# A two-layer decoder step: expert rows scattered by the token tiles and read back by SyncE's queue

## The diff under test

Each token tile keeps its own modulated rows (`HN` has five buffers and no longer two). `h_d` is now the item buffer itself, 24 items of 128 rows. GpSimd scatters each tile's 4 KB rows straight to it, with ten indirect DMAs, as soon as `dest_i` is there and before the item tables are done; `slot_d`, the token numbers, the first store to `h_d` and the gathers are gone. SyncE's queue reads each item's rows back with a plain strided DMA, the first two behind the scatter and ahead of further weight units, the later ones between the weight units. VectorE's third and fourth low parts wait until the scatter has read `HN`, which overlies them. The whole of `h_d`, 128 x 24 rows of 4 KB, is zeroed near the start from a zeroed buffer of its own, on GpSimd's queue between the zeroes of `y_d` and the bias rows.

```diff
-        HN = [view(2 * SPLIT * UW, D), view(2 * SPLIT * UW + D, D)]
+        HN = [view((2 * SPLIT - 2) * UW + t * D, D) for t in range(TILES)]
...
 (SyncE, moe_loads)
+                sp.wait_ge(S("scattered"), 16 * 2 * TILES * (l + 1))
+                for j in range(2):
+                    sp.dma_start(HG[j], h_items[:, j, :]).then_inc(S(f"rows_in{j}"), 16)
                 sp.wait_ge(S("tables"), l + 1)
...
+                def rows_of(j, k):
+                    sp.wait_ge(S(f"hg_ps{j}"), (first + k) * 2 + 4)
+                    sp.dma_start(HG[j], h_items[:, bass.ds(k * 2 + (2 + j), 1), :].rearrange("p o d -> p (o d)"))\
+                        .then_inc(S(f"rows_in{j}"), 16)
...
                         load_unit(l, bass.ds(e, 1), unit, u % RAW)
+                        if upto > len(UNITS) and u in (8, 10):
+                            rows_of(u // 10, k)
...
 (GpSimd, at the start)
+            zero_h = view(8 * TOK, D)
+            nc.gpsimd.memset(zero_h, 0.0).then_inc(S("zeros"), 1)
...
-            pool.dma_start(slot_d.rearrange("(p i) o -> p (i o)", p=P), zero_i[:, :]).then_inc(S("slot_zero"), 16)
+            pool.dma_start(h_items, zero_h.rearrange("p (o d) -> p o d", o=1).to_broadcast([P, ITEMS, D])).then_inc(S("h_zero"), 16)
...
 (GpSimd, experts)
-                for t in range(TILES):
-                    pool.wait_ge(S("hn"), TILES * m + t + 1)
-                    pool.dma_start(h_d[cols(t), :], HN[t % 2][0:rows(t), :]).then_inc(S(f"h_st{t % 2}"), 16)
-                pool.wait_ge(S("slot_zero"), 16)
-                pool.wait_ge(S("tables"), l + 1)
+                pool.wait_ge(S("h_zero"), 16)
+                pool.wait_ge(S("dest_rdy"), l + 1)
                 for k in range(2):
                     for t in range(TILES):
                         R = rows(t)
-                        pool.indirect_dma_start(out=slot_d, ..., in_=tok[0:R, t:t + 1], in_offset=None).then_inc(S("scattered"), 16)
+                        pool.indirect_dma_start(out=h_d, ..., in_=HN[t][0:R, :], in_offset=None).then_inc(S("scattered"), 16)
-                pool.wait_ge(S("scattered"), 16 * 2 * TILES * (l + 1))
-                pool.dma_start(slot_i[:, :], slot_d...).then_inc(S("slots_in"), 16)
...
-                gather(0, 0)
-                gather(1, 0)
                 with pool.Fori(0, last) as k:
-                    gather(0, k + 1)
-                    gather(1, k + 1)
                     store(0, k)
                     store(1, k)
...
 (VectorE)
-                take_rows(0, first)
+                for u in range(SPLIT):
+                    if u == 2:
+                        take_rows(0, first)
+                        dve.wait_ge(S("scattered"), 16 * 2 * TILES * (l + 1))
+                    low_unit(start, u)
```

More of the change, by code:

```diff
@@ L52 @@
 assert ITEMS >= NE + (2 * TOK) // P and ITEMS % 2 == 0
-N_CONST = 5
+N_CONST = 4
 EARLY = 4
@@ L170, in trunk @@
         mod_d = dram("mod_d", (DEPTH, DEC + 1, 6 * D))
-        h_d = dram("h_d", (TOK, D))
-        slot_d = dram("slot_d", (P * ITEMS, 1), I32)
+        h_d = dram("h_d", (P * ITEMS, D))
+        h_items = h_d.rearrange("(p i) d -> p i d", i=ITEMS)
         y_d = dram("y_d", (P * ITEMS, D))
@@ L192, in trunk @@
         rotc = sb("rotc", [P, 2, TILES, P])
-        tok = sb("tok", [P, TILES], I32)
         zero_i = sb("zero_i", [P, ITEMS], I32)
@@ L205, in trunk @@
         np_i = sb("np_i", [P, DEPTH], I32)
-        slot_i = sb("slot_i", [P, ITEMS], I32)
-        slot_c = sb("slot_c", [P, 2], I32)
         dest_c = sb("dest_c", [P, 2, TILES], I32)
@@ L721, in modulated @@
                         transposes([bank[6 + g][:, q * R:(q + 1) * R] for q in range(4)],
-                                   [HN[t % 2][0:R, (4 * g + q) * P:(4 * g + q + 1) * P] for q in range(4)], "ht_ps")
+                                   [HN[t][0:R, (4 * g + q) * P:(4 * g + q + 1) * P] for q in range(4)], "ht_ps")
                     if m % 2 and t:
@@ L1333, in _ @@
             act.dma_start(rotc[:, :, :, :], A["rotc"]).then_inc(S("const_in"), 16)
-            act.dma_start(tok[:, :], A["tok"]).then_inc(S("const_in"), 16)
             act.dma_start(wr[:, :, :], A["w_router"].rearrange("(k p) e -> p k e", p=P)).then_inc(S("const_in"), 16)
@@ L1360, in _ @@
                     act.wait_ge(S("y_rdy"), 2 * TILES)
+                    act.wait_ge(S("h_zero"), 16)
                 act.dma_start(GNB, A["gn_ret_g"][0:1, hp * D:(hp + 1) * D].to_broadcast([P, D])).then_inc(S("gn_in"), 16)
@@ L1717, in _ @@
             nc.gpsimd.memset(zero_f, 0.0).then_inc(S("zeros"), 1)
-            pool.wait_ge(S("zeros"), 2)
+            zero_h = view(8 * TOK, D)
+            nc.gpsimd.memset(zero_h, 0.0).then_inc(S("zeros"), 1)
+            pool.wait_ge(S("zeros"), 3)
             pool.wait_ge(S("hn"), TILES)
@@ L1778, in experts @@
                         R = rows(t)
-                        pool.indirect_dma_start(out=slot_d, out_offset=bass.IndirectOffsetOnAxis(ap=dest_i[0:R, k, t:t + 1], axis=0),
-                                                in_=tok[0:R, t:t + 1], in_offset=None).then_inc(S("scattered"), 16)
-                pool.wait_ge(S("scattered"), 16 * 2 * TILES * (l + 1))
[L1783 to L1787, removed]
-                first, last = pairs(pool, l)
[L1790 to L1798, removed]
+                        pool.indirect_dma_start(out=h_d, out_offset=bass.IndirectOffsetOnAxis(ap=dest_i[0:R, k, t:t + 1], axis=0),
+                                                in_=HN[t][0:R, :], in_offset=None).then_inc(S("scattered"), 16)
+                pool.wait_ge(S("tables"), l + 1)
+                first, last = pairs(pool, l)
                 def store(j, k):
@@ L1865, in modulate @@
                     dve.wait_ge(S("bc_in"), 64 * m + 64)
+                    if m == 3:
+                        dve.wait_ge(S("kv_st"), 16 * 3 * TILES)
                 R = rows(t)
                 sc_, sh = (SC[:, 0, :], SC[:, 1, :]) if t == NT else SCALE_SHIFT if m else (BC[:, 0, :], BC[:, 1, :])
[L1868 to L1873, removed]
+                TT(HN[t][0:R, :], X[0:R, t, :], sc_[0:R, :], ALU.mult)
                 dve.drain()
-                TT(HN[t % 2][0:R, :], HN[t % 2][0:R, :], sh[0:R, :], ALU.add).then_inc(S("hn"), 1)
+                TT(HN[t][0:R, :], HN[t][0:R, :], sh[0:R, :], ALU.add).then_inc(S("hn"), 1)
             def low(*key):
@@ L2255, in route @@
                     D_()
-                    dve.tensor_copy(dest_i[:, k, :], r1)
+                    last = dve.tensor_copy(dest_i[:, k, :], r1)
                     D_()
+                last.then_inc(S("dest_rdy"), 1)
                 W_ = ITEMS - NE + 2
@@ L2289, in low_unit @@
                         .then_inc(S("lo_rdy"), 1)
-                first = pairs_before(dve, l)
-                for u in range(SPLIT):
-                    low_unit(first, u)
+                start = pairs_before(dve, l)
                 first, last = pairs(dve, l)
@@ L2474, in _ @@
             dve.wait_ge(S("w_step"), 1)
-            dve.wait_ge(S("zeros"), 4)
+            dve.wait_ge(S("zeros"), 5)
             for b in range(DEC):
```

## The program it belongs to

```
def grouped_moe(h, w_router, b_router, w_gate, w_up, w_down):
    logits = h @ w_router + b_router
    probs = softmax(logits)
    ...
    vals, idx = lax.top_k(jnp.where(in_grp, probs, -jnp.inf), 2)
    gates = (one_hot(idx) * (vals / vals.sum(-1))[..., None]).sum(-2)
    y = 0
    for e in range(16):
        a = silu(h @ w_gate[e]) * (h @ w_up[e])
        y = y + gates[..., e:e + 1] * (a @ w_down[e])
    return y

x = layer_norm(ALPHA * x + g2 * grouped_moe(x * (1 + sc2) + sh2, ...))
```

## Where the time went without the edit

| what | value |
|---|---|
| time, median of three runs | 2243.41 us (2242.83 to 2243.67) |
| profiled execution, its time and its span | 2239.77 us, 2238.0 us |
| TensorE busy | 1759.9 us, 79% |
| VectorE busy | 1219.9 us, 55% |
| DMA queue q1 (SyncE and ScalarE), q0 (GpSimd) | 322.26 MB, 73.53 MB |
| experts of layer 0: `tables` signalled, first transposes | 898.5 us, 931.84 us |
| experts of layer 1: last copy to `dest_i` ended, first transposes | about 1849.0 us, 1882.75 us |
| DMA traffic, expert stage of layer 0, 951 to 1175 us | 368, 393, 391, 393 GB/s in slices of 56 us |
| VectorE's first bias add, and the weight split that follows it | 94.1 us, 98.39 us |

### Profiler output for the unedited kernel

One profiled execution on the slowest core, in us unless ns is written; L12 is line 12 of the kernel. 1 busy time (PEld: TensorE's weight loads), 2 busy tenths in 40 slices (PEclk: granted clock), 3 DMA queues, 4 the chain that ended last, 5 costly groups with the idle time before them and its releaser, 6 DMA issues.

```text
span 2238.0 us, 22663 instructions
## 1 busy us (share of the span) xinstructions
PE 1759.9 (79%) x7673; PEld 1216.3 (54%) x7673; DVE 1219.9 (55%) x1772; ACT 860.2 (38%) x1033; POOL 223.7 (10%) x242
## 2 busy tenths in 40 slices
PE   3799898889898994399999079984577943999990
PEld 0555335565335763278777056662344742787870
DVE  1332353332355337398988662247723373989876
ACT  1222122222123212288786222233443022787861
POOL 0000000000000000312220200000000003121201
PEclk7799969899969995599999589966775956999995
DMA  8344184344282333399998421231001244999973
GB/s 308 143 171 172 69 295 146 126 168 172 75 301 91 128 96 113 132 368 393 391 393 327 165 76 57 63 92 62 1 1 38 68 179 142 367 393 392 393 294 124
DMA packets 199192, 418.66 MB, mean 187 GB/s; under 512 B 16909, under 2 KB 21069, under 8 KB 199094
## 3 DMA queue, kind: packets, MB, share of 16 engines
q1 hardware_dynamic: 169730, 322.26, 40.4%
q0 software_dynamic: 22128, 73.53, 8.8%
q10 hardware_dynamic: 7254, 21.85, 2.9%
HBM read 367.57 MB, written 50.03 MB: 187 GB/s over the span
## 4 chain that ended last, share of the span: by engine, by line
PE 57%; DVE 15%; DMA 12%; issue 5%; DVEq 4%; ACT 4%; POOL 1%; ACTq 1%; POOLq 0%; SPq 0%
PE bank L659 24%; PE bank L1015 18%; PE bank L643 3%; DMA RING<-in_w_in_ret 3%; DMA RING<-in_w_gate 3%; PE bank L681 2%; ACT WH L1493 2%; PE bank L917 1%; DVE RINGR L1881 1%; POOL slot_d L1779 1%; PE bank L936 1%; DVEq L2443 1%; DVE X L1940 1%; DVE X L1938 1%; ACT RINGR L1296 1%
## 5 line engine op out<-in xcount | busy, mean ns | idle before, releaser
L2288 DVE TENSOR_TENSOR WL<-RING,WH 128x2048 fp32r<-128x2048 f32 x192 | 435.8, 2289 | 72.0 <-ACT WH L1493 70.1
L659 PE MATMUL bank<-RINGR,HTH 128*128 128x512 f32 (+2 forms) x1440 | 467.7, 409 | 0.6 <-DVE HTL L1890 0.5
L1493 ACT ACTIVATE WH<-RING 128x2048 fp32r<-128x2048 f32 x192 | 364.6, 1915 | 113.6 <-PE bank L1015 89.7
L643 PE MATMUL bank<-cst,M 128*128 128x128 f32 (+3 forms) x721 | 124.9, 308 | 264.1 <-DMA M<-h_d,slot_c 81.1
L659 PEld LDWEIGHTS bank<-RINGR,HTH 128*128 128x128 f32 (+1 forms) x1440 | 249.0, 181 | 115.6 <-issue 37.1
L659 PE MATMUL bank<-RINGR,HTL 128*128 128x512 f32 (+3 forms) x720 | 288.5, 401 | 0.0
L643 PEld LDWEIGHTS bank<-cst,M 128*128 128x128 f32 (+3 forms) x721 | 99.4, 165 | 298.5 <-DMA M<-h_d,slot_c 81.3
L1881 DVE TENSOR_TENSOR RINGR<-RING,RINGR 128x2048 fp32r<-128x2048 f32 (+1 forms) x48 | 105.8, 2210 | 214.2 <-ACT RINGR L1296 187.8
L1015 PE MATMUL bank<-WH,HGH 128*128 128x512 f32 x512 | 204.2, 399 | 3.0 <-DVE HGL L2299 3.0
L1015 PE MATMUL bank<-WH,HGL 128*128 128x512 f32 x512 | 201.2, 393 | 0.0
L1015 PE MATMUL bank<-WL,HGH 128*128 128x512 f32 x512 | 200.9, 392 | 0.0
(11 more groups left out here) (293 smaller groups left out, 2414.4 us busy)
## 6 DMA issues: line engine op xcount, KB each, us to landing
RING<-in_w_gate SPq DMA_DIRECT2D x64, 1024.0 KB, 11.3
RING<-in_w_up SPq DMA_DIRECT2D x64, 1024.0 KB, 12.2
RING<-in_w_down SPq DMA_DIRECT2D x64, 1024.0 KB, 11.2
RING<-in_w_mod SPq DMA_DIRECT2D x48, 1024.0 KB, 7.5
RING<-in_w_in_ret SPq DMA_DIRECT2D x24, 1024.0 KB, 9.3
RING<-in_state_ret SPq DMA_DIRECT2D x16, 1024.0 KB, 7.9
out_ret_sample<-RING POOLq DMA_DIRECT2D x16, 1024.0 KB, 7.0
RING<-in_w_in_dsa SPq DMA_DIRECT2D x10, 1024.0 KB, 5.1
```

What stands on the lines that cost most here:

```text
L643: last = pe.transpose(d_, s_, ident[0:r, 0:r])
L659: last = pe.matmul(out, x_[:, c, :], w_[:, c, :], start=start and c == n == 0, stop=stop and c == 3 and n == 2)
L1493: act.activation(WH[:, u % SPLIT, :, :], raw(u % RAW), ACT.Copy).then_inc(S("hi_rdy"), 1)
L2288: TT(WL[:, u % SPLIT, :, :], raw(u % RAW), WH[:, u % SPLIT, :, :].bitcast(F32), ALU.subtract)\
```

## On the chip

Change in run time: +0.55%.

The changed kernel takes 2255.01 us (median of 6 runs, 2251.1 to 2259.3), beside 2243.12 us for the kernel before (median of 6 runs, 2237.47 to 2249.59). The ratio is 1.0055, with a 95% interval of 1.0035 to 1.0075: slower, by 11.9 us in the medians. The profiled execution took 2259.3 us with a span of 2257.6 us.

A forecast was written before the change was run, and what follows sets the result against it. The prediction took TensorE's wait on a chain of small DMAs to bound each expert start. It summed 2243.4 - 25 (expert starts) + 28 (retention layer), and predicted 2247 us, between 2225 and 2265.

The forecast's parts named there:

- The sum: Whole kernel: 2243.4 - 25 + 28, a few us above the time before; forecast 2247 us.
- The expert starts: Start of each layer's experts: transposes 13 us earlier in layer 0 and 12 us earlier in layer 1.
- rows of 4 KB keep pace with their issue: Expert starts: proviso that 4.3 MB of scattered rows keep up, so the scatters take about as long as before.
- the gain would last: Rest of the expert stages: same bytes at 390 GB/s, so about 25 us of gain stays.
- 7.20 us of issue ahead of the first gather: Layer 0's expert start: part of the 35.6 us stretch before the transposes, absent from the chain forecast after the change.
- The retention layer: Bias rows behind the zeroes land at 117 to 127 us, not 83; TensorE stands 20 to 30 us; 28 with clock.
- the sharing: Retention layer: the zeroes share the DMA engines with weight units of 9.2 us each; no separate size given.
- The lower clock: Retention layer: TensorE starts again at a lower clock after standing 20 to 30 us; 28 us with that.
- The way to the other side: Retention layer: zeroes run beside the weights without delaying the bias rows; only the 25 us gain is left, 2218 us.

## Review

### Why the prediction was right, and where it was not

The main cause of the slowdown: the change writes 12.6 MB of zeroes near the start of the program, and they hold TensorE up by 24.0 us in the retention layer. The faster expert starts win 25.8 us, but GpSimd's first `tensor_tensor` of each expert stage, now at the end of the stage, takes 9.2 of them back. Moved to a stretch in which the DMA queues were nearly idle, they cost next to nothing, and the kernel took 2227.65 us, 17 us less than before the change; put alone into the kernel before, they made it 18.8 us slower.

The forecast was 2247 us, between 2225 and 2265, with slower as the likeliest side; the kernel took 2255.01 us and is slower. The sum came out 8 us low, one of its steps did not hold, and another had one of two causes.

- **The expert starts.** The forecast was 13 and 12 us earlier transposes in the two layers, since the token numbers, their reading back and the gather's issue go, and ten scatters of whole rows take no longer than ten of numbers. The traces show 14.1 and 11.7 us. That rows of 4 KB keep pace with their issue held: the last scatter landed 3.28 us after it was issued.
- **That the gain would last, 25 us in all: this step failed.** Of 25.8 us won, 9.2 were lost again at the end of the stages. I took the 7.20 us of issue ahead of the first gather for a cost of the gather, which goes with it. It is the price of GpSimd's first `tensor_tensor` of the stage with the drain that the kernel puts behind it. In the changed kernel the first one stands ahead of the collection of the outputs, where everything waits for it: the gap there went from 1.25 to 7.92 us in layer 0 and from 1.26 to 5.45 in layer 1. With one small `tensor_tensor` more behind the scatters, the gaps fell to 2.20 and 2.17 us and the kernel took 2244.46 us. In layer 0 a part was made up behind it: the last store of `y` was 11.4 us late (1243.37 for 1231.93 us) and the last store of `x` 16.4 (1327.53 for 1311.09), so that 5.0 us stayed; in layer 1 it is 4.2. The Trainium skill, in "GPSIMD Engine Reference", section 2.1 (Instruction dispatch), says that the first call of a freshly loaded routine pays about 6 us that no instruction of the profile shows, and takes the figure from the gap behind a `MODIFY_POOL_CONFIG` record; the 6.7 us more in layer 0 agree with that in size, and two such records stand ahead of that `tensor_tensor`, at 1243.9 us. In layer 1 there are none, and the gap is still 4.2 us longer than before, so that what is waited for there stays open.
- **The retention layer: the size was near, and the wait that I named was one of two.** I put 28 us on it, because the bias rows would queue behind the zeroes until 117 to 127 us and VectorE would stand there. VectorE did wait for them until 122.22 us, as the wait that ended last, and the loss was 24.0 us. But the weight unit whose split into a high and a low part TensorE waits for there was late too: ScalarE started on it at 116.87 us, in the kernel before at 96.45, since the zeroes took about three quarters of the DMA traffic. With the bias rows put ahead of the zeroes the kernel still took 2248.4 us, and TensorE still lost 19.4 us at this place. Late weights alone cost most of it, and the order on the queue was worth 4.6 us; I had noted the sharing and given it no price. That the size came out so near is in part luck, as the two delays happen to end within 6 us of each other. The lower clock that I added behind the wait cost nothing more: TensorE started again below its full 2.4 GHz in both kernels, with a granted clock of 0.54 from 103 to 108 us before and of 0.66 from 127 to 132 us after. The Trainium skill, in "DMA: Bandwidth & Descriptors", section "Issuing engines are not separate DMA queues", says that transfers of different engines run on the same 16 DMA engines and interleave; the trace agrees, with 8.27 MB of the zeroes and 3.14 MB of weights moved in the same 28 us, and with 1235 packets on the queue of the zeroes and 1234 on that of the weights from 94 to 112 us.
- **The sum.** With the measured terms, the loss in the retention layer, the two gains and the two parts taken back, it is 24.0 - 14.1 - 11.7 + 5.0 + 4.2 = +7.4 us; the medians differ by 11.9, and the interval of the ratio begins at 7.9. The profiled pair differs by 19.5 us. Of that 5.7 us arise in the attention layer, where VectorE is 19.9 us behind the kernel before at 1545.87 us and 25.6 us behind at 1572.40; the granted clock there was 0.50, TensorE's lower level of 1.2 GHz, from 1540 to 1560 us, beside 0.73 from 1520 to 1540 in the kernel before. Whether the change causes them stays open. The same stretch lost 5.7 us with the bias rows put first and 6.7 with the zeroes moved later, but 1.8 with the extra `tensor_tensor` and 2.1 with the zeroes alone in the kernel before, and each has one trace. The 4.5 us by which the medians exceed the sum may lie there; no run shows it.
- **The way to the other side** that I named, 2218 us if the zeroes run beside the weights without delaying the bias rows, for example in another order on the queue, did not hold: with that order the kernel took 2248.4 us, because beside the zeroes the weights are late as well. Only with the zeroes moved away from these weights, to 219.84 us, did it take 2227.65 us; the 9 us that are left to 2218 are about what GpSimd's first `tensor_tensor` took back.

### What to carry to other kernels

A bulk write that nobody waits for is not free: put it where the profile's DMA row is low, and look which transfers of other queues are in flight beside it, not only which stand behind it on its own queue. When a chain is shortened, ask of every idle piece in it whether it belongs to the instruction that goes or is a first-use cost that the next instruction of that kind will pay, and whether that one stands on the path.

### What the runs showed of the hardware that was not expected

Two busy DMA queues shared by packets and not by bytes. From 94 to 112 us GpSimd's queue moved 1235 packets and SyncE's 1234, but with 5.06 and 2.46 MB a packet of the zeroes holds about 4 KB and one of the weights about 2 KB, so that the weights got 2.46 of 7.52 MB; a weight unit that lands in 9.9 us without the zeroes took 28.2 beside them. With the zeroes alone in the kernel before it is the same: 1099 and 1100 packets from 96 to 112 us.

GpSimd's first `tensor_tensor` of an expert stage with its drain held the next indirect DMA for 7.92 us in layer 0 and again for 5.45 in layer 1, although a `tensor_tensor` had run in layer 0. The operation itself takes 0.20 us; the drain behind it lasts 7.34 and 4.88 us, and 0.72 where others have run in the stage. One such operation with a drain behind the scatters, some 310 us earlier, was enough to bring the gap to 2.2 us.
